# GLU weights in long rows with seven jobs side by side, later casting loads, and a closer order in the mixing stage

**Profiler page.** The page is one execution under the profiler, slowest core; times in us unless marked ns, Lnnn a source line. Parts: engine busy times, 40 slices in busy tenths (PEclk is TensorE's granted clock), DMA queues, the critical chain, the costliest instruction groups (busy, mean ns, idle before and its releaser), DMA issues.

```text
span 1463.6 us, 20813 instructions; the slowest of 8 cores (1432.3 to 1463.6 us)
## 1 busy us (share of the span) xinstructions
PE 1350.2 (92%) x6729; PEld 650.1 (44%) x6863; DVE 774.4 (53%) x1413; ACT 477.6 (33%) x798; POOL 205.3 (14%) x202
## 2 busy tenths in 40 slices
PE   3599999993899999999999898989999999999997
PEld 1244445541445454545444454544444444444443
DVE  2344544410655646474746556455665665655644
ACT  0222223322324242333323242424434334334332
POOL 0131211111301212121212011110000000000000
PEclk8889999997899999999999999999999999999999
DMA  9964878559514192736534352476335444453331
GB/s 306 255 223 143 152 161 163 130 108 156 110 37 109 16 153 42 132 64 119 97 84 87 74 119 45 116 246 185 82 135 142 143 148 116 155 162 101 143 117 58
DMA packets 220473, 187.77 MB, mean 128 GB/s; under 512 B 137488, under 2 KB 189008, under 8 KB 215120
## 3 DMA queue, kind: packets, MB, share of 16 engines
q1 hardware_dynamic: 198976, 161.80, 40.0%
q0 software_dynamic: 16784, 18.35, 10.3%
q10 hardware_dynamic: 4608, 6.29, 1.5%
HBM read 152.31 MB, written 58.75 MB: 144 GB/s over the span
## 4 chain that ended last, share of the span: by engine, by line
PE 84%; DVE 5%; DMA 4%; SPq 3%; issue 3%; ACT 0%; POOL 0%; DVEq 0%; ACTq 0%; POOLq 0%
PE ps L319 63%; PE ps L325 8%; PE ps L334 7%; PE ps L472 3%; PE ps L343 2%; SPq L1257 2%; DVE sb_t L974 2%; DMA sb_W<-a_d 2%; DMA sb_us<-x 1%; DMA a_d<-sb_ms 1%; DVE sb_us L969 1%; PE ps L431 1%; SPq L1254 1%; PE ps L484 1%; DVE sb_us L981 0%
## 5 line engine op out<-in xcount | busy, mean ns | idle before, releaser
L319 PE MATMUL ps<-sb_hT,sb_W 128*128 128x512 bf16 x2980 | 700.0, 383 | 15.0 <-DVE sb_t L974 2.9
L319 PEld LDWEIGHTS ps<-sb_hT,sb_W 128*128 128x128 bf16 x3056 | 298.3, 99 | 347.2 <-issue 39.4
L1099 POOL TENSOR_TENSOR sb_small<-sb_small,sb_neghalf 128x1 f32<-128x1 f32 x96 | 72.5, 755 | 862.3 <-DVE sb_small L1031 466.3
L1109 POOL TENSOR_TENSOR sb_W<-sb_E,sb_xs 128x768 bf16<-128x768 bf16 x64 | 100.4, 1588 | 296.9 <-PE ps L472 292.9
L319 PE MATMUL ps<-sb_us,sb_W 128*128 128x512 bf16 x501 | 115.4, 379 | 12.7 <-DVE sb_us L981 9.6
L319 PE MATMUL ps<-sb_W 128*128 128x512 bf16 x502 | 120.6, 386 | 0.6
L319 PE MATMUL ps<-sb_aT,sb_W 128*128 128x512 bf16 x502 | 120.3, 388 | 0.7
L334 PE MATMUL ps<-sb_W,sb_t 128*128 128x512 bf16 x499 | 115.5, 384 | 0.8 <-DVE sb_aT L881 0.2
L881 DVE TENSOR_SCALAR sb_aT<-ps,sb_cols 128x256 bf16<-128x256 f32 x128 | 55.7, 479 | 105.3 <-PE ps L472 104.9
L1004 DVE SCALAR_TENSOR_TENSOR sb_ms<-ps,sb_sg 128x512 bf16<-128x512 f32 x56 | 38.3, 691 | 91.9 <-PE ps L319 91.2
L319 PEld LDWEIGHTS ps<-sb_us,sb_W 128*128 128x128 bf16 x512 | 49.4, 98 | 74.7 <-issue 16.3
(11 more groups left out here) (121 smaller groups left out, 1376.0 us busy)
## 6 DMA issues: line engine op xcount, KB each, us to landing
sb_xs<-x SPq DMA_DIRECT2D x16, 512.0 KB, 10.6
sb_W<-w_ada SPq DMA_DIRECT2D x8, 1024.0 KB, 21.3
hT_d<-sb_hT SPq DMA_DIRECT2D x8, 1024.0 KB, 7.9
sb_W<-w_in POOLq DMA_DIRECT2D x8, 1024.0 KB, 18.6
sb_hT<-hT_d SPq DMA_DIRECT2D x64, 128.0 KB, 4.3
y_d<-sb_aT SPq DMA_DIRECT2D x16, 512.0 KB, 4.2
mb_d<-sb_ms SPq DMA_DIRECT2D x64, 128.0 KB, 2.4
sb_W<-y_d SPq DMA_DIRECT2D x8, 1024.0 KB, 14.1
```

What stands on the lines that cost most here:

```text
L319: last = pe.matmul(bank[:, :], w[:, kc, lc * 128:(lc + 1) * 128], src[:, kc, :], start=(kc == 0), stop=(kc == 7))
L1099: pool.tensor_tensor(out=rstd1[k][:, :], in0=tmp1[k][:, :], in1=neghalf[:, 0:1], op=ALU.pow).then_inc(p_pow, 1)
L1109: pool.tensor_tensor(out=o, in0=E8.ap().unsqueeze(1).unsqueeze(3).to_broadcast([128, 2 * NQ, 8, NP]), in1=cwp6[:, g, :, :].unsqueeze(2).to ...
```

**Old kernel.**

| | us |
|---|---|
| median of 3 runs | 1454.17 |
| lowest, highest | 1452.66, 1472.92 |
| the profiled execution | 1465.2 |
| its span on core 0, the slowest | 1463.6 |
| spans of cores 1 to 7 | 1458.8, 1456.9, 1445.5, 1432.3, 1440.3, 1444.6, 1448.0 |

**Reference program.**

```python
mod = c @ w_ada + b_ada
shift, scale, gate = split(mod, 3)
h = rmsnorm(x, g_pre) * (1 + scale) + shift
p = h @ w_in                       # 1024 x 8192: val, glu, zA, u, v, zB, gA, gB
y_a = silu(layernorm(causal_conv31(val * sigmoid(glu)))) * silu(zA) @ w_conv_out
s = tril(W_s) mixing of layernorm(gelu(v)) in chunks of 128 positions
y_b = (gelu(u) * s * silu(zB)) @ w_sgu_out
out = rmsnorm(x + gate * ((sigmoid(gA) * y_a + sigmoid(gB) * y_b) @ w_o), g_final)
```

**Patch.** The head. The four f32 blocks of slots 0 to 3 become eight pieces, each 128 rows of `w_in` with all four column blocks: 8 KB rows, 1 MB. They pass through four buffers; pieces 4 to 7 are issued after both engines have narrowed the piece four before. VectorE narrows slots 0 and 1, GpSimd slots 2 and 3; ScalarE none. x of tile 1 is loaded behind all eight. For tile 0, seven jobs (four gg, three gv) fill seven banks side by side, one step of seven matmuls for each piece; the eighth job follows. `UNITS` and `GSEQ` go: tiles run whole, tile 1's transposes stand in tile 0's last two pairs and tiles 1 to 3 get the places of statistics and transposes that the later ones have.

GpSimd's casting loads. Slots 4, 5 come one tile earlier, as do 8, 9 and 6; 7 and 10 come within the GLU stage; 11, 12, 13 wait for both first `a_load`s, and stand ahead of the first taps.

The mixing stage. s(i,6) stands ahead of gb(i,1). The W_o steps move to zb 1, 3, 5, 7 and yb 0 to 3. In the last tile `moments` stands after block 2 and the mean row ahead of uf(5).

```diff
-WO_PLACES = [("zb", 1), ("zb", 4), ("zb", 7), ("v", 1), ("v", 3), ("u", 2), ("u", 4), ("yb", 3)]
+WO_PLACES = [("zb", 1), ("zb", 3), ("zb", 5), ("zb", 7), ("yb", 0), ("yb", 1), ("yb", 2), ("yb", 3)]
-UNITS = [(0, 0), (1, 0), (0, 1), (1, 1)] + [(i, h) for i in range(2, NT) for h in range(2)]
-GSEQ = {(i, 4 * h + k): 4 * n + k for n, (i, h) in enumerate(UNITS) for k in range(4)}
+HEAD = [("gg", 0, j) for j in range(4)] + [("gv", 0, j) for j in range(3)]
 def turn_jobs(i, j):
-    if i + 1 >= NT or i == 0:
+    if i + 1 >= NT:
         return []
-    k = 2 * (j - (4 if i == 1 else 3))
+    if i == 0:
+        return [(1, 4 * (j - 6) + k) for k in range(4)] if j >= 6 else []
+    k = 2 * (j - 3)
     return [(i + 1, k), (i + 1, k + 1)] if 0 <= k < 8 else []
...
-        for k in range(3):
-            jobs += [("gb", i, k), ("s", i, 5 + k)]
-        jobs += [("gb", i, 3)]
+        jobs += [("gb", i, 0), ("s", i, 5), ("s", i, 6), ("gb", i, 1), ("s", i, 7), ("gb", i, 2), ("gb", i, 3)]
...
+            def head():
+                filled = [begin(*key) for key in HEAD]
+                for kc in range(8):
+                    pe.wait_ge(d_w, 2 * kc + 2)
+                    pe.wait_ge(a_hT, kc + 1)
+                    for bank, (kind, _, j) in zip(filled, HEAD):
+                        last = pe.matmul(bank[:, :], slot(0 if kind == "gg" else 1)[:, kc, j * 128:(j + 1) * 128],
+                                         hT[0][:, kc, :], start=(kc == 0), stop=(kc == 7))
+                        if kc == 7:
+                            last.then_inc(pe_job, 1)
+                channels(begin("gv", 0, 3), slot(1), 3, hT[0])
...
-            act.wait_ge(l_w32[0][0], 16)
-            for kc in range(4):
-                act.activation(out=slot(0)[:, kc, :], in_=w32[0][0][:, kc, :], func=AF.Identity).then_inc(a_w, 1)
...
-            for b in range(2):
-                dve.wait_ge(l_w32[b][1], 16)
-                for k in range(4):
-                    dve.tensor_copy(out=slot(b)[:, 4 + k, :], in_=w32[b][1][:, k, :]).then_inc(d_w, 1)
+            for kc in range(8):
+                dve.wait_ge(l_w32[kc], 16)
+                for k, cb in ((0, 2), (1, 0)):
+                    dve.tensor_copy(out=slot(k)[:, kc, :], in_=w32[kc % 4][:, cb * T:(cb + 1) * T]).then_inc(d_w, 1)
...
-            for q in range(2, NT):
-                if q == 2:
-                    places = [(0, k) for k in (4, 5, 5, 6, 6, 7, 7, 7)]
-                elif q == 3:
-                    places = [(2, k) for k in (0, 0, 1, 1, 1, 2, 2, 2)]
+            for q in range(1, NT):
+                if q == 1:
+                    places = [(0, k) for k in (0, 1, 1, 2, 2, 3, 3, 4)]
...
-                    if c in (1, 3):
-                        wo_at(i, ("v", c))
-                if i == NT - 1:
-                    moments()
+                    if i == NT - 1 and c == 2:
+                        moments()
...
-            narrow(1, 0)
+            for kc in range(8):
+                pool.wait_ge(l_w32[kc], 16)
+                for k, cb in ((2, 3), (3, 1)):
+                    pool.tensor_copy(out=slot(k)[:, kc, :], in_=w32[kc % 4][:, cb * T:(cb + 1) * T]).then_inc(p_w, 1)
...
+                if q == 2:
+                    pool.wait_ge(p_w, 16)
+                    pool.wait_ge(d_w, 16)
+                    arrive(4, 5)
+                elif q in (3, 4):
+                    pool.wait_ge(pe_job, at[("ada", 0)] + 1)
+                    arrive(q + 5)
+                elif q >= 5:
+                    arrive({5: 6, 6: 7, 7: 10}[q])
...
-            pool.wait_ge(l_hr[0], 128)
-            arrive(7, 10, 11, 12, 13)
+            for k in range(2):
+                pool.wait_ge(l_ap[k], 16)
+            arrive(11, 12, 13)
...
-            block32(0)
-            block32(1)
+            for kc in range(8):
+                if kc >= 4:
+                    sp.wait_ge(d_w, 2 * (kc - 4) + 2)
+                    sp.wait_ge(p_w, 2 * (kc - 4) + 2)
+                sp.dma_start(out=w32[kc % 4], in_=win_d[kc * 128:(kc + 1) * 128, 0:4 * T]).then_inc(l_w32[kc], 16)
             x_load(1)
...
+            x_load(2)
```

**Estimate beforehand.** TensorE, busy 92% of the span, was taken as the bound, so only its waits could be won: -12 - 19.3 + 1.5 - 5 - 3 = -37.8 us on core 0, taken as -34 from the 1454.17 median: 1420 us, range 1407 to 1442.

**After the run.** The kernel now needs 3.2% less time.

| | before | after |
|---|---|---|
| median, us | 1453.41 | 1418.04 |
| lowest, highest | 1449.31, 1472.92 | 1405.7, 1485.42 |
| ratio, 95% interval | | 0.9681 (0.9642 to 0.9721) |

What follows compares the result with a forecast made beforehand.

Steps and rivals of the forecast that it cites:

- While w_ada moves in 8 KB rows it is 335 GB/s: Head: the new weight pieces, in the same long rows, would move at this rate instead of 265 GB/s.
- Piece 7 at 62.9: Head: the last of eight weight pieces lands at 62.9 us, the pieces coming 2.96 us apart.
- Casts, 1.3 us for the last one: Head: VectorE and GpSimd narrow the last piece in 1.3 us, between 1.2 side by side and 1.9 in turn.
- GLU stage -12: Head and first tiles of the GLU stage: 12 us less, ends -4 and -17, last product at 316.6.
- Seam -19.3: Between GLU and mixing: first convolution at E+22.5 instead of E+41.8, 19.3 us less, ends -17.3 and -24.6.
- rivals B and D: B: seam keeps its wait, 1432 us, chance 0.14. D: late casting loads make it slower than before, chance 0.04.
- Tile 7 -3: Last mixing tile: moving `moments` and the mean row saves 3 us, range -1 to -3.5.
- W_o steps -5: Mixing tiles 5 and 6: moving the W_o steps saves 2 x 2.9 us, 0.8 given back; -5, range -2 to -7.
- rival E: Mixing: the "closer" edits do nothing, which costs 8 us, 1428 us; inside the forecast's range, no chance of its own.
- a typical slowest core lies between these two: Total: core 0's -37.8 us and -27 with core 3's shorter seam wait; a typical slowest core taken at -34.
- Rival C: Whole kernel: fuller stretches pull the slow die's clock down by 0.015, giving 1442 us; chance 0.06.
- Rival A: Head: gains nothing as pieces land late after issue, last ones near 76 us, giving 1432 us; chance 0.14.

Runs made afterwards that it cites:

- r_rows: Changed kernel with each 1 MB piece loaded as four transfers of 2 KB rows into the same buffer; ratio to before 0.9695.
- r_cols: Changed kernel with each piece fetched in the old shape, 512 rows of one column block, 2 KB rows 32 KB apart; 1416.08 us.
- x_early: Changed kernel with the statistics of tile 1's first row block ahead of tile 0's first product on VectorE; ratio to before 0.9661.
- c_dve: Changed kernel with all four casts of each piece on VectorE and none on GpSimd; ratio to before 0.9689.
- m_s: Changed kernel with s(i,6) back behind gb(i,1), the order of s jobs as before; ratio to before 0.9681.
- m_mom: Changed kernel with `moments` and the mean row back in their old places in the last tile; 1408.59 us, ratio to before 0.9764.
- u_head: Changed kernel with the GLU stage's head and tile order as before, seam and mixing as changed; ratio to before 0.9862.
- u_seam: Changed kernel with GpSimd's late casting loads as before, slots 7 and 10 to 13 ahead of the GLU output's last write and loads; ratio to before 0.9869.
- s_three: Changed kernel with the casting loads of slots 11 to 13 issued without waiting for the GLU output's two loads; ratio to before 0.9722.

**Why the prediction was right, and where it missed.**

The median, 1418.04, is 2 us from the 1420 forecast, and that is luck: it is the mean of two executions, 1405.88 and 1430.19, neither of them near it. By the ratio the kernel takes some 1407 us, a gain of 47 where 34 were forecast, at the edge of the range (1407). By steps:

- **"While w_ada moves in 8 KB rows it is 335 GB/s"**, and so the weights would: the rate was right (332 on core 2, 317 on core 0), the reason for the most part wrong, and this is the step of the mechanism that failed. The prediction put the 265 GB/s of before down to rows of 2 KB; `r_rows` has such rows at 307 to 321, and only the old shape of `r_cols` comes down to 261 to 300. Of 9.7 us that this shape adds between w_ada's last matmul and the last casts, the short rows have 1.4. By the Trainium skill (DMA: Bandwidth & Descriptors, Bandwidth) some 358 GB/s is what a core can get: after's best core, 332, is near it, `r_cols` far from it.
- **Piece 7 at 62.9**: it came at 66.1, 3.2 late. The last w_ada piece was taken at 41.65 instead of 39.2, ada's result came at 45.6 instead of near 42, so piece 4 was issued at 47.0 instead of 44, and the casts of pieces 4 to 7 start 3.3 us apart where those before start 2.5 apart. Half of the 3.2 is this execution's start, as w_ada's first piece is taken at 20.02 where the prediction had 18.46; from the last w_ada piece to piece 7 it took 24.5 us where 23.7 were forecast. The transposes at 83.56 (80.5 forecast) are late by the same 3: the chain in between was placed rightly (17.45 us, 17.6 forecast), with VectorE as its bound (`x_early`).
- **Casts, 1.3 us for the last one**: 1.18 and 1.62 side by side, done after 1.65. Each engine's pair grows by 0.45 us over its own 0.72 and 1.17; 1.65 lies between 1.2 (free) and 1.9 (in turn), nearer to the latter. Cast by cast the trace has VectorE's first at 0.43 us, as in `c_dve`, and GpSimd's first, begun 0.03 later, at 0.87 where it takes 0.61 alone. The Trainium skill (SBUF — State Buffer, SBUF: two separate sides) makes the pair of ports an exclusive lock on which the other engine blocks. That fits these single casts; the sum is 0.2 less than the full price in turn. Either way the price stayed off the end, as `c_dve` shows.
- **GLU stage -12**: -16.9. Tile 1's transposes start 7.5 us later than before, with 10.6 us more work done: the head itself won 3.1 (forecast 6.1). Between tile 1's and tile 3's transposes the old order took 73.5 us and the new one 53.9, 9.0 more than the 10.6 that moved (forecast 6.0: besides the 3.49 us wait and the cold matmuls two of 1.2 and 1.4 us went, which the prediction set against the stepwise start). The last 4.8 is none of the change's doing: from there to E core 0 took 179.1 us before, at a granted clock of 0.96, and 174.3 after, at 0.99; core 4 took 174.3 before too, at 0.99.
- **Seam -19.3**: -20.1. First convolution at E+21.7, forecast E+22.5; second load at E+17.35, forecast E+18.3; wait 6.35, forecast 7. Slots 12 and 13 came at E+49, not E+63: rivals B and D are out, since beside SP's small traffic three casting loads need 30 us.
- **Tile 0 +1.5**: +0.7 on core 0. **s 0**: 0 (`m_s`). **Tile 7 -3**: -3.3 (`m_mom`).
- **W_o steps -5**: -7.8. The 0.8 given back at yb(0) to yb(3) never came, and the two tiles are 4.2 and 3.6 us shorter, more than the 2.9 read off tile 5. Mis-sized by 2.8; rival E is out.
- **"a typical slowest core lies between these two"**: the prediction scaled its sum for core 0 down from 37.8 to 34 for cores with shorter waits. That was the wrong way round. The metric is the slowest core, and the edits took away what set the cores apart: waits for transfers. In `u_head` E is spread over 12.8 us, in `r_cols` over 7.6, in after over 3.0; in `u_seam` the first convolution after E is spread over 10.9 us, in after over 0.9. The slowest core gains what it had lost by being slowest.
- **The missing 13 us** (47 against 34): the scaling is 3.8 of them. With the clock taken out (4.8 us above, 10.5 below) core 0 gained 58.8 - 15.3 = 43.5 where the sum had 37.8: 5.7 more, half of it the W_o steps. The other 3 are within the interval, by which the gain is 41 to 52 us.
- **Rival C** (the clock takes it back) is out: 0.988 to 0.993 on cores 0, 1, 6 and 7, against 0.964 to 0.984 in the profiled execution of before. Some 10.5 us of core 0's 58.8 are clock: from tile 7 to the end it took 544.9 us before where core 4 took 534.4, with a granted clock of 0.98 against 1.00 in 935 to 1430 us. They belong to that execution, and are no gain of the change.
- **Rival A** (the ring of four turns too slowly) is out: the pieces of after land 9.2 to 10.6 us after their issue, not 23, and the old head of `u_head` costs the slowest core 14 us.

**What to carry to other kernels.**

Where eight cores share the work and the slowest counts, look at the spread of a wait over the cores, and credit an edit that removes a wait for transfers with the wait of the slowest core, not of a typical one. When a queue's order holds a small product back behind a wait (the taps here), ask for which of the two the next engine waits; here five taps moved ahead of a wait were worth 8 us. Loads of equal row length can differ in rate by which rows follow one another: try the order and shape of the reads before putting a low rate down to the length of the rows. And where two runs are held against each other by a time far into the kernel, take a stretch within it that both share (17.45 us on every core of after), or the start's scatter is read as a gain.

**What the runs showed of the hardware.**

Casting loads on GpSimd's queue hold up transfers on another queue: on core 0 a write of 512 KB lands 2.9 us after its issue without them (after), and 19.8 us with three ahead (`s_three`). The casting loads' queue has 75.1% of the DMA engines' time from 312 to 334 us there. Rows of 2 KB read as four neighbouring transfers of 128 rows move at 307 to 321 GB/s, rows as long read as one transfer of 512 rows at 261 to 300 (`r_rows`, `r_cols`, 42 to 64 us, all cores). VectorE and GpSimd at work on casts together slow each other by 0.45 us a pair; VectorE alone does both shares in 1.43 us, faster than the two together in 1.65 (`c_dve`, after).
